# Attention scores over all 128 rows with zeros in the keys, and a final norm in halves

## What was changed

The key tokens are no longer written twice. kT becomes two tensors of 128 rows, one with the keys of a head in rows 0 to 63 and zeros below, one with zeros above and the keys in rows 64 to 127; gpsimd sets both to zero one stage earlier, and ScalarE fills each token tile by four copies of 64 rows in place of one of 128. A score matmul then takes all 128 rows of qT, where the other head of the pair meets the zeros. The room comes from qT (three chunks used in turn) and o_tok (one tile). In the final norm the product of x with the norm's weights is made by VectorE before the reciprocal root is there, and ScalarE scales it; the second token tile's squares are taken in halves, its right half stays on VectorE, and the left half is stored through ScalarE's queue.

```diff
-    return 4 * n if n <= 2 else 8 + 2 * (n - 2)
+    return 2 * n
+
+
+def q_chunk(half, t):
+
+    return (2 * half + t) % 3
...
         q_tok = scratch[:, 0:1024].rearrange("p (t n) -> p t n", t=NT)
-        kd_tok = scratch[:, 1024:2048].rearrange("p (t n) -> p t n", t=NT)
-        o_tok = kd_tok
-        v_tok = scratch[:, 2048:2560].rearrange("p (t n) -> p t n", t=NT)
-        qT = scratch[:, 2560:4608].rearrange("p (h n) -> p h n", h=NQ // 2)
-        kT = scratch[:, 4608:5632].rearrange("p (h n) -> p h n", h=NKV)
+        k_tok = scratch[:, 1024:1536].rearrange("p (t n) -> p t n", t=NT)
+        o_tok = scratch[:, 1024:1536]
+        v_tok = scratch[:, 1536:2048].rearrange("p (t n) -> p t n", t=NT)
+        qT = scratch[:, 2048:3584].rearrange("p (c h n) -> p c h n", c=3, h=HALF)
+        kT_both = scratch[:, 3584:5632]
+        kT = [scratch[:, 3584:4608].rearrange("p (h n) -> p h n", h=NKV),
+              scratch[:, 4608:5632].rearrange("p (h n) -> p h n", h=NKV)]
         pT = scratch[:, 5632:6656].rearrange("p (s n) -> p s n", s=2)
...
-            sp.wait_ge(fin_ready, 2)
+            sp.wait_ge(fin_first, 1)
             sp.dma_start(out[0, 0:P, :], fin[:, 0, :]).then_inc(stored, 16)
-            for half in range(2):
-                part = slice(half * W, (half + 1) * W)
-                sp.wait_ge(fin_ready, 2 + half + 1)
-                sp.dma_start(out[0, P:2 * P, part], fin[:, 1, part]).then_inc(stored, 16)
+            sp.wait_ge(fin_right, 1)
+            sp.dma_start(out[0, P:2 * P, W:D], fin[:, 1, W:D]).then_inc(stored, 16)
             sp.wait_ge(stored, 16 * (NT + 1))
...
                     pool.wait_ge(qk_ps, n - 1)
-                if n < 2:
-                    dst = kd_tok[:, n, :].rearrange("p (h c e d) -> p c h e d", h=heads, c=2, e=2)
-                    dsts = [dst[:, 0], dst[:, 1]]
-                else:
-                    dsts = [q_tok[:, n % 2, :].rearrange("p (h e d) -> p h e d", h=heads, e=2)]
-                for to in dsts:
-                    pool.tensor_tensor(to[:, :, 0, :], a[:, :, 0, :], b[:, :, 1, :], ALU.subtract).then_inc(rope_out, 1)
-                    pool.tensor_tensor(to[:, :, 1, :], a[:, :, 1, :], b[:, :, 0, :], ALU.add).then_inc(rope_out, 1)
+                tok = k_tok[:, n, :] if n < 2 else q_tok[:, n % 2, :]
+                to = tok.rearrange("p (h e d) -> p h e d", h=heads, e=2)
+                pool.tensor_tensor(to[:, :, 0, :], a[:, :, 0, :], b[:, :, 1, :], ALU.subtract).then_inc(rope_out, 1)
+                pool.tensor_tensor(to[:, :, 1, :], a[:, :, 1, :], b[:, :, 0, :], ALU.add).then_inc(rope_out, 1)
             for m in range(len(STAGES) + 1):
-                for t in range(NT):
+                for t in range(NT if m < len(STAGES) else 1):
                     i = 2 * m + t
...
                                        ALU.pow).then_inc(rstd_ready, 1)
+                if m + 1 < len(STAGES) and STAGES[m + 1] == ATTN:
+                    pool.memset(kT_both, 0.0).then_inc(k_pads_ready, 1)
                 if m < len(STAGES) and STAGES[m] == ATTN:
...
                         rope_sums(n)
+
+            last = 2 * len(STAGES) + 1
+            pool.wait_ge(fin_sq_ready, 1)
+            pool.tensor_scalar(fin_sq[:, 2:3], fin_sq[:, 0:1], EPS, None, ALU.add).then_inc(fin_eps_ready, 1)
+            pool.wait_ge(fin_eps_ready, 1)
+            pool.wait_ge(fin_sq_ready, 2)
+            pool.tensor_scalar(mean_sq[:, last:last + 1], fin_sq[:, 1:2], fin_sq[:, 2:3], None,
+                               ALU.add).then_inc(fin_eps_ready, 1)
+            pool.wait_ge(fin_eps_ready, 2)
+            pool.tensor_tensor(rstd[:, last:last + 1], mean_sq[:, last:last + 1], minus_half[:, :],
+                               ALU.pow).then_inc(fin_rstd_ready, 1)
...
                         t = n % 2
-                        to = kT[:, :, t * P:(t + 1) * P] if n < 2 else \
-                            qT[:, HALF * (n // 2 - 1):HALF * (n // 2), t * P:(t + 1) * P]
-                        act.activation(to, tp4[t], ACT.Copy).then_inc(qkT_ready, 1)
+                        if n >= 2:
+                            act.activation(qT[:, q_chunk(n // 2 - 1, t), :, :], tp4[t], ACT.Copy).then_inc(qkT_ready, 1)
+                            return
+                        if n == 0:
+                            act.wait_ge(k_pads_ready, 1)
+                        for to in range(2):
+                            for of in range(2):
+                                last = act.activation(kT[to][to * HD:(to + 1) * HD, of::2, t * P:(t + 1) * P],
+                                                      tp4[t][of * HD:(of + 1) * HD, 0:2, :], ACT.Copy)
+                        last.then_inc(qkT_ready, 1)
...
                     y_hi_attn(3)
-                for t in range(NT):
-                    if s + 1 < len(STAGES):
+                if s + 1 < len(STAGES):
+                    for t in range(NT):
                         norm_hi(m + 1, t)
-                    squares(m + 1, t)
+                        squares(m + 1, t)
+
+            last = len(STAGES)
+            squares(last, 0)
+            act.wait_ge(rstd_ready, 2 * last + 1)
+            act.wait_ge(xg_ready, 1)
+            act.activation(fin[:, 0, :], fin[:, 0, :], ACT.Copy, scale=rstd[:, 2 * last:2 * last + 1]).then_inc(fin_first, 1)
+            act.wait_ge(sq_ready, 2 * last + 1)
+            for half in range(2):
+                part = slice(half * W, (half + 1) * W)
+                act.wait_ge(x_ready, 4 * (last - 1) + 2 + half + 1)
+                act.activation(gated[:, part], x[:, 1, part], ACT.Square, scale=1.0 / math.sqrt(D),
+                               accum_out=fin_sq[:, half:half + 1]).then_inc(fin_sq_ready, 1)
+            act.wait_ge(fin_rstd_ready, 1)
+            act.wait_ge(xg_ready, 2)
+            act.activation(fin[:, 1, 0:W], fin[:, 1, 0:W], ACT.Copy,
+                           scale=rstd[:, 2 * last + 1:2 * last + 2]).then_inc(fin_left, 1)
+            act.wait_ge(fin_left, 1)
+            act.dma_start(out[0, P:2 * P, 0:W], fin[:, 1, 0:W]).then_inc(stored, 16)
...
                         dve.wait_ge(pv_done, last + 1)
-                        if b >= 2:
-                            dve.wait_ge(o_ps_T, b - 1)
-                        dve.tensor_tensor(o_tok[:, t, :].rearrange("p (h d) -> p h d", d=HD),
+                        if b >= 1:
+                            dve.wait_ge(o_ps_T, b)
+                        dve.tensor_tensor(o_tok.rearrange("p (h d) -> p h d", d=HD),
                                           o_ps[half][:, :].rearrange("p (h d) -> p h d", d=HD),
...
                     y_lo_attn(3)
-                for t in range(NT):
-                    residual(m + 1, t, 0.5 if kind == FF else 1.0)
-                    if s + 1 < len(STAGES):
+                if s + 1 < len(STAGES):
+                    for t in range(NT):
+                        residual(m + 1, t, 0.5 if kind == FF else 1.0)
                         norm_lo(m + 1, t)
+            last = len(STAGES)
+            residual(last, 0, 0.5)
             dve.wait_ge(g_fin_landed, 16)
-            for t in range(NT):
-                i = 2 * len(STAGES) + t
-                dve.wait_ge(rstd_ready, i + 1)
-                for half in range(2):
-                    part = slice(half * W, (half + 1) * W)
-                    dve.scalar_tensor_tensor(out=fin[:, t, part], in0=x[:, t, part], scalar=rstd[:, i:i + 1],
-                                             in1=g_fin[:, part], op0=ALU.mult, op1=ALU.mult).then_inc(fin_ready, 1)
+            dve.wait_ge(x_ready, 4 * (last - 1) + 2)
+            dve.tensor_tensor(fin[:, 0, :], x[:, 0, :], g_fin, ALU.mult).then_inc(xg_ready, 1)
+            residual(last, 1, 0.5, (0,))
+            dve.wait_ge(x_ready, 4 * (last - 1) + 3)
+            dve.tensor_tensor(fin[:, 1, 0:W], x[:, 1, 0:W], g_fin[:, 0:W], ALU.mult).then_inc(xg_ready, 1)
+            residual(last, 1, 0.5, (1,))
+
+            rstd_last = rstd[:, 2 * last + 1:2 * last + 2]
+            dve.wait_ge(fin_rstd_ready, 1)
+            dve.scalar_tensor_tensor(out=fin[:, 1, W:D], in0=x[:, 1, W:D], scalar=rstd_last,
+                                     in1=g_fin[:, W:D], op0=ALU.mult, op1=ALU.mult).then_inc(fin_right, 1)
...
-            def transpose_rows(rows_of, bank, done):
-                for n in range(HALF):
+            def transpose_rows(rows_of, bank, done, blocks=HALF):
+                for n in range(blocks):
                     last = pe.transpose(tp[bank][:, n * P:(n + 1) * P], rows_of[:, n * P:(n + 1) * P], ident[:, :])
...
                             pe.wait_ge(y_lo_done, 4 + 1)
-                        transpose_rows((kd_tok if n < 2 else q_tok)[:, n % 2, :], n % 2, qk_ps)
+                        if n < 2:
+                            transpose_rows(k_tok[:, n, :], n, qk_ps, 2)
+                        else:
+                            transpose_rows(q_tok[:, n % 2, :], n % 2, qk_ps)
...
```

(19 more changed lines are left out.)

## What the kernel has to compute

```python
def rmsnorm(x, g):
    y = x32 * lax.rsqrt(jnp.mean(x32 * x32, axis=-1, keepdims=True) + RMS_EPS)
    return y.astype(x.dtype) * g
...
    q = apply_rope(q, cos, sin)
    k = apply_rope(k, cos, sin)
...
    s = jnp.einsum('bnqkgd,bnskd->bnkgqs', qb, kw).astype(jnp.float32) * scale
...
    p = jax.nn.softmax(jnp.concatenate([s, sink], axis=-1), axis=-1)[..., :-1].astype(h.dtype)
    o = jnp.einsum('bnkgqs,bnskd->bnqkgd', p, vw).reshape(B, S, N_Q_HEADS * HEAD_DIM)
    return o @ w_o
...
    return rmsnorm(x, ln_final)
```

## Where the time went without the edit

| what | value |
|---|---|
| time, median of 3 | 935.6 us (935.37 to 935.81) |
| the profiled execution: its own time | 935.29 us |
| the profiled execution: its span | 933.5 us |
| TensorE matmul busy | 918.5 us (98%) |
| VectorE busy | 732.1 us (78%) |
| ScalarE busy | 440.6 us (47%) |
| gpsimd busy | 27.2 us (3%) |
| the chain that ended last | PE 87%, DVE 5%, DMA 3%, ACT 2%, issue 2% |

### One profiled run, no edit

How to read it: one execution, slowest core, us unless ns; L and a number is a source line. 1 busy time by engine, 2 the same in 40 slices (tenths; PEclk the granted TensorE clock), 3 DMA queues, 4 the chain that set the end, 5 groups by cost and what they waited for, 6 DMA issues and landing times.

```text
span 933.5 us, 12971 instructions
## 1 busy us (share of the span) xinstructions
PE 918.5 (98%) x4203; PEld 758.1 (81%) x4203; DVE 732.1 (78%) x1286; ACT 440.6 (47%) x615; POOL 27.2 (3%) x55
## 2 busy tenths in 40 slices
PE   7999999999999999999999999999999999999996
PEld 6788888788888888888888888888878888888885
DVE  5988888768756988888889888887676689888884
ACT  6453444456444444435365353444575463444432
POOL 1000000000000000000000000000411000000000
PEclk9999999999999999999999999999999999999999
DMA  8765665448624665656457565664350187565622
GB/s 267 231 214 191 188 217 179 153 144 291 225 96 157 209 216 179 204 179 197 149 172 246 178 196 191 188 216 136 136 180 5 47 283 230 184 219 178 200 94 70
DMA packets 122101, 168.83 MB, mean 181 GB/s; under 512 B 8588, under 2 KB 98772, under 8 KB 122068
## 3 DMA queue, kind: packets, MB, share of 16 engines
q1 hardware_dynamic: 121936, 168.35, 56.2%
q10 hardware_dynamic: 132, 0.04, 0.0%
HBM read 167.31 MB, written 1.05 MB: 180 GB/s over the span
## 4 chain that ended last, share of the span: by engine, by line
PE 87%; DVE 5%; DMA 3%; ACT 2%; issue 2%; POOL 0%; SPq 0%; DVEq 0%; POOLq 0%; ACTq 0%
PE acc L1115 28%; PE proj L1099 18%; PE proj L1101 18%; PE proj L1100 18%; DVE scratch L783 2%; DVE in_lo L711 2%; DMA raw_out<-in_w_ff_out 1%; DVE out_lo L718 1%; PE tp L1150 1%; ACT in_hi L424 1%; DMA raw_in<-in_w_ff_in 1%; PE tp L1163 1%; DMA raw_in<-in_attn_w_qkv 1%; PE proj L1291 1%; PE acc L1317 1%
## 5 line engine op out<-in xcount | busy, mean ns | idle before, releaser
L1099 PE MATMUL proj<-in_hi,xT_hi 128*128 128x512 f32 x848 | 332.2, 392 | 0.9 <-DVE gated L774 0.6
L1101 PE MATMUL proj<-in_hi,xT_lo 128*128 128x512 f32 x848 | 330.1, 389 | 0.0
L1100 PE MATMUL proj<-in_lo,xT_hi 128*128 128x512 f32 x848 | 330.0, 389 | 0.0
L711 DVE TENSOR_TENSOR in_lo<-raw_in,in_hi 128x1024 fp32r<-128x1024 f32 x212 | 251.1, 1224 | 41.5 <-ACT in_hi L424 41.0
L424 ACT ACTIVATE in_hi<-raw_in 128x1024 fp32r<-128x1024 f32 x212 | 212.8, 1050 | 16.9 <-PE proj L1101 6.0
L468 ACT ACTIVATE gated<-proj,rstd 128x256 f32<-128x256 f32 x88 | 41.7, 474 | 337.1 <-PE proj L1101 337.0
L783 DVE STREAM_TRANSPOSE scratch<-gated 32x128 f32<-32x128 f32 x640 | 193.5, 302 | 8.3
L1099 PEld LDWEIGHTS proj<-in_hi,xT_hi 128*128 128x128 f32 x848 | 159.2, 188 | 36.0 <-issue 1.3
L1101 PEld LDWEIGHTS proj<-in_hi,xT_lo 128*128 128x128 f32 x848 | 159.2, 188 | 33.1
L1100 PEld LDWEIGHTS proj<-in_lo,xT_hi 128*128 128x128 f32 x848 | 159.3, 188 | 32.4
L718 DVE TENSOR_TENSOR out_lo<-raw_out,out_hi 128x1024 fp32r<-128x1024 f32 x96 | 113.7, 1222 | 13.2 <-ACT out_hi L432 11.9
(11 more groups left out here) (105 smaller groups left out, 442.5 us busy)
## 6 DMA issues: line engine op xcount, KB each, us to landing
raw_in<-in_w_ff_in SPq DMA_DIRECT2D x352, 256.0 KB
raw_out<-in_w_ff_out SPq DMA_DIRECT2D x88, 512.0 KB, 4.2
raw_in<-in_conv_w_in SPq DMA_DIRECT2D x24, 512.0 KB
raw_in<-in_attn_w_qkv SPq DMA_DIRECT2D x12, 512.0 KB
raw_out<-in_conv_w_out SPq DMA_DIRECT2D x8, 512.0 KB, 5.5
raw_out<-in_attn_w_o SPq DMA_DIRECT2D x8, 512.0 KB, 3.7
x<-in_x SPq DMA_DIRECT2D x2, 512.0 KB, 4.8
scratch<-in_ln_final SPq DMA_DIRECT2D x1, 512.0 KB, 4.3
```

Of the source, the lines that this page charges most:

```text
L711: dve.tensor_tensor(in_lo[:, slot, 2 * q:2 * q + 2, :], raw_in[:, 2 * q:2 * q + 2, :], in_hi[:, slot, 2 * q:2 * q + 2, :].bitcast(F32), AL ...
L1099: pe.matmul(proj[t][:, :], x_hi, in_hi[:, slot, k, :], start=(k == 0), stop=False)
L1100: pe.matmul(proj[t][:, :], x_hi, in_lo[:, slot, k, :], start=False, stop=False)
L1101: last = pe.matmul(proj[t][:, :], x_lo, in_hi[:, slot, k, :], start=False, stop=(k == KD - 1))
```

## On the chip

Change in run time: -0.22%.

The changed kernel took 933.83 us (median of 9 runs, 932.88 to 935.08) against 935.81 us: a ratio of 0.9978 (95% interval 0.9969 to 0.9987), 2 us faster. A later series on one chip gave 932.79 against 935.41 us, 0.9974 (0.9965 to 0.9983). The profiled execution took 933.6 us, its span (first to last instruction) is 931.3 us, 2.2 us less than before. Time and span do not fall alike: in every run of the change the time exceeds the span by 2.2 to 2.3 us, in every run of the kernel before whose span is on record by 1.8 to 1.9. So 0.4 us of what the span gained does not reach the time; no run shows what takes it.

A forecast was written before the change was run, and what follows sets the result against it. TensorE was taken to bound the kernel almost everywhere, from attention to the last down projection. Score rows 3.5, less key copies 0.6 and softmax waits 0.3, plus tail 1.0, gave 3.6 us saved: 932.0 us, range 930.3 to 934.3.

The forecast's parts named there:

- The prediction's rival: Score matmuls: extra time is the data type's, gains nothing; copies and waits cost 2 us, tail gives 1: 936.6 us; chance unstated.
- Ten places at 0.35 us, 3.5 us: Attention's ten separate score places: 128 rows throughout save 0.14 us going into and 0.21 out of the 64-row form, about 3.5 us.
- Four key copies instead of one, 0.6 us back: Attention's start: ScalarE's four 64-row key copies delay the query copy the first scores await; fewer transposes return part; 0.6 us charged.
- 0.3 us of new waits for the softmax: Attention: some of TensorE's gain turns into waits for the softmax, costing 0.3 us.
- The memset of the keys costs nothing: gpsimd's zeroing of the keys runs a whole feed-forward stage earlier than attention, so it costs nothing.
- Attention as a whole, 2.6 us: Attention stage: 3.5 us gained from score rows, less 0.6 for key copies and 0.3 for softmax waits.
- Tail, 1.0 us: After the last matmul: halved last square and final multiplies on two engines save 1.1 us, VectorE's added product costs 0.1.

## Afterwards

### Why the prediction was right in direction and too large

The forecast was 932.0 us, 3.6 us faster, from 930.3 to 934.3; 933.83 us was measured, 2 us faster, and 932.79 us, 2.6 us faster, in a later series.

The main cause of the outcome is the row count of the score matmuls. With the whole change in place but the scores on 64 rows again, the kernel took 936.69 us against 935.29 before the change: the whole gain was gone, and 1.4 us more. In the trace each of eight places cost 0.20 us in the scores and 0.20 us in the matmuls behind them, and with 128 rows both went, though the data are float32 as before. The prediction's rival, that the data type and not the rows sets the extra time, is out. The page "TensorEngine Tiling (Array Packing)" of the Trainium skill states under "Key Properties" that changing the tiling mode drains TensorE. The trace is in line with it, with 0.39 us at each of the eight places; that a drain takes this time is not shown.

The 1.6 us that the forecast had too much lie in three places: the tail (0.5 us), the stage behind attention (0.74 us in the trace) and 0.4 us between span and time.

Point by point:

- *Ten places at 0.35 us, 3.5 us.* Direction right, size 3.05 us: eight places gave 0.39 us, but of the two with 16 short records one gave 0.05 us and the other, the first of all, lost 0.12, since those records themselves became longer (1.64 to 1.78 us on the chain). The prediction took all ten as alike.
- *Four key copies instead of one, 0.6 us back.* Right in kind, 0.77 us: the first scores began 31.22 us into the stage instead of 30.45. With two of the four copies left out (two key heads then stay at zero) it was 30.29 us, and the kernel took 932.09 instead of 932.79 us. The prediction put the four copies at 1.6 us, though four times its 0.47 is 1.88; they took 1.55.
- *0.3 us of new waits for the softmax.* They did not come: the one pause ahead of a transposition of probabilities that the chain shows is 0.12 us before and after.
- *The memset of the keys costs nothing.* Right: from the transposes of x at the start of its stage to those of the next, 182.07 us before and 182.11 after.
- *Attention as a whole, 2.6 us.* The trace has 2.59 us, and that close a match is luck in part: the ten places gave less and the copies cost more, while the 0.3 us of waits did not come and another 0.3 us was gained that the sum did not have, most of it in a wait for gpsimd and in transposes.
- *Tail, 1.0 us.* The term of the sum that missed by most: 0.53 us between the traces of before and after. The last issue of a store did come 0.9 us earlier behind the last matmul, but the step stopped at the issue. The two last stores of 256 KB used to go out 0.7 us apart on one queue and now leave together on two, and they land after 2.7 and 2.9 us instead of 2.0 and 2.1. Even 0.53 us is not settled: with the new attention and the old norm, the end of the span stood 6.71 us behind the last matmul, against 6.61 with both halves and 7.14 with neither. In time, the final norm alone gave 934.7 against 935.29 us, with an interval that reaches from none to 1.7 us, and the whole change (0.9978 and 0.9974 of before) was no faster than its attention half alone (0.9973). So in time no run shows a gain of the norm that is clear of the noise.
- *What the sum did not have.* The stage behind attention took 0.74 us back in one trace of the change and 0.35 in another: the first weights landed later there, and TensorE waited (0.51 and 0.19 us) for VectorE's low parts. The load issued just ahead of those weights landed in 4.9 us in the first trace and in 4.7 in the second, and also in 4.7 with the scores on 64 rows, where the stage lost 0.43 us; it took 4.2 or 4.3 us in all other traces, none of which has this loss. Among these are the change with half of the key copies and the attention half alone, where the stage ended as early or nearly so (737.87 and 739.44 us against 739.13). So coming early is not the cause; what sets it stays open. And 0.4 us of what the span gained does not show in the time: the time exceeds the span by 1.9 us before, 2.0 with the attention half, 1.8 with the norm half and 2.3 with both, and this stays open too.
- *TensorE's clock.* Not foreseen either. With the attention half alone, one wait of 2.47 us ahead of the first scores was followed by a granted clock of 0.50 (1.2 GHz) for some 3 us, 1.3 us lost. In a second profile of the change a wait of 2.02 us was followed by none. Two of the change's ten later runs had a mean granted clock of 0.997 and took 934.1 us, the others at most 932.90. That those runs lost it at this place is argued from the one trace, not shown; the mean also takes in the time behind the last matmul, where the granted clock falls to 0.50 in every trace.

### What to carry to other kernels

Where short matmuls on part of the rows stand between full ones, read what the matmuls behind them take: zeros in the unused rows can be cheaper than the smaller row count, if the copies that place the data are off the path of the first one. Look at each length by itself: here four records of 256 columns gained, 16 of 128 hardly or not. Follow a tail to the landing of its last transfer and not to its issue. And a longer wait of the busiest engine can cost more than its length, as in one trace here.

### What was not expected of the hardware

Scores of 128 columns on 128 rows ran slower than on 64 (16 records in 1.78 us against 1.64), while those of 256 columns ran faster (four in 0.86 us against 1.06). A single wait of 2.47 us was followed by half the clock, one of 2.02 us was not. The same 512 KB load at the same place in the program took 4.2 us in one trace and 4.9 in another.
